# Three PSUM banks instead of two for the transposed probabilities of a latent-attention stage

## The chip, the cores and the metric

The kernel runs on one core of one Trainium2 chip. The metric is the device time of one launch in microseconds (us), the median of three runs. Five engines work side by side, each with its own instruction queue: TensorE (PE; its weight loads are listed apart as PEld), VectorE (DVE), ScalarE (ACT), GpSimd (POOL) and SyncE (SP, which only issues transfers here). They wait for each other through semaphores.

## The reference

One inference step of a two-layer encoder trunk on 1024 prompt tokens, 16 meta tokens and 32 new tokens of a second stream, with a past of 512. Layer 1 is attention with a forget gate ("fox"), layer 2 is latent attention ("mla") with 8 heads. The change touches layer 2 alone. For each head:

```
logits = (q_nope . k_nope + q_rope . k_rope) * MLA_SCALE
logits = where(chunk(key) <= chunk(query), logits, NEG)
p      = softmax(logits)
o      = p @ v                      # then o * silu(gate), and one output projection over all heads
```

Everything is float32. A float32 product is made as three passes of rounded halves (hi x hi, hi x lo, lo x hi), so each operand of a product is split into a rounded part "hi" and a rest "lo" before TensorE reads it.

## The kernel before

The program runs the fox layer, then a stage of latents and projections, then the eight latent heads (from 860 us to about 1198 us of the profiled execution), then the output projection with the final norm. The change lies in the eight heads, in the function `latent_attention`.

A head has eight query tiles i = 0 to 7 of 128 queries. For a tile:

1. `scores(h, i)` on PE writes the logits into the score banks, PSUM banks 0 to 2. Tiles 0 to 2 use bank 0, tiles 3 to 6 use banks 0 and 1, and only tile 7 (`mla_pieces`) uses banks 0, 1 and 2, a third of the 1044 keys in each. There are five matmuls to a piece: three passes (L85 to L87) and two of the rotary part (L2515, L2516).
2. `row_max(h, i)` on DVE (L2874) reads the score banks, adds the mask, writes the masked logits to SBUF and takes the row's extreme. It raises `max_done`; the next tile's scores wait for that.
3. `exp(h, i)` on ACT (L2732), then `rescale(h, i)` on DVE (reciprocal L2882, scaling L2885), which raises `probs_ready`.
4. `turn_probs(h, i, groups)` on PE (L2529) transposes the probabilities in blocks of 128 keys, up to four blocks to a group, one PSUM bank to a group. Tiles 0 to 2 have one group, tiles 3 to 6 two, tile 7 three (4, 4 and 1 blocks).
5. `turn_probs` on ACT (L2740) copies the group out of PSUM as the rounded part `pT_hi`; then `turn_probs` on DVE (L2897) subtracts that from the PSUM bank to make `pT_lo`. Only this second reader frees the bank (`turn_free`).
6. `values(h, j)` on PE multiplies a pair of tiles 2j and 2j+1 with the values. It waits until all groups of the odd tile are freed.

The helper class `Uses` numbers all groups in order and deals them out to banks in turn: the n-th group gets bank n mod 2, here PSUM bank 3 or 4 (`PT = bank[3:5]`). A head has 14 groups. Before a group, PE waits for the semaphore of its bank, `turn_free[b]`, which says that the group two before has been read by DVE.

The order of work on each engine is written out by hand. On PE, around the end of a head:

```
i = 6:  scores(h,7)    key_chunk(h+1,0)  values(h,2)  [value blocks]  turn_probs(h,6, both groups)
i = 7:  scores(h+1,0)  turn_probs(h,7, first two groups)  key_chunk(h+1,1)
        turn_probs(h,7, last group)  key_chunk(h+1,2)
i = 0:  scores(h+1,1)  values(h,3)  [value blocks]  turn_probs(h+1,0) ...
```

On DVE, at the same place: `rescale(h,7)`, `gated`, the subtractions of tile 6, `row_max(h+1,0)`, the subtractions of the first two groups of tile 7, `rescale(h+1,0)`, `key_chunk(h+1,1)`, the subtraction of the last group, `key_chunk(h+1,2)`. On ACT: the copies of tile 6, the first two copies of tile 7, `exp(h+1,0)`, `key_chunk(h+1,1)`, the last copy, `key_chunk(h+1,2)`. The last head has no next head; parts of the output projection (`end_product`) stand between its last steps, and ACT and POOL split the weights and the outputs of the earlier heads (`end_o`) for it at the same time. SP issues the loads of those outputs once PE has finished head 7's last gate chunk; ACT rounds them and POOL subtracts behind that.

A gate projection (`gate_chunk`, 24 matmuls) stands after the transpositions of tiles 1, 3 and 5 in heads 1 to 6, and after those of tiles 0, 1 and 2 in head 7; in head 0 all of the gate is done ahead. In even heads, blocks of the value projection (`value_block`) stand before the transpositions of tiles 0, 2, 4 and 6 (of tiles 0, 3 and 5 in head 0).

Of the kernel before, what the change touches and what calls it, by code (L numbers as in the profile page):

```python
# [27 lines left out]
HEADS = 8  # L28
# [46 lines left out]
def prob_groups(i):  # L75

    blocks = list(range(i + 2))
    return [blocks[n:n + 4] for n in range(0, len(blocks), 4)]


def three_pass(pe, out, terms, start=True, stop=True):

    n = len(terms)
    for k, (lh, ll, rh, rl) in enumerate(terms):
        pe.matmul(out, lh, rh, start=start and k == 0, stop=False)  # L85
        pe.matmul(out, lh, rl, start=False, stop=False)  # L86
        last = pe.matmul(out, ll, rh, start=False, stop=stop and k == n - 1)  # L87
    return last
# [1457 lines left out]
def projection_order():  # L1546

    order = [("K", 0, c) for c in range(3)] + [("G", 0, c) for c in range(3)]
    for h in range(HEADS):
        for i in range(8):  # L1550
            if i == 6 and h + 1 < HEADS:
                order += [("K", h + 1, 0)]
            order += [("V", h // 2, b) for b in value_blocks(h, i)]
            order += [("G", h, c) for c in gate_due(h, i)]
            if i == 7 and h + 1 < HEADS:
                order += [("K", h + 1, c) for c in (1, 2)]
    return order


def latent_attention(nc, m, dram):  # L1560


    bank = m.bank
    PT, O, PJ = bank[3:5], bank[5], bank[6:8]
    ident = m.ident
    KC, KQ = KV_LORA // P, Q_LORA // P
    PAIRS = HEADS // 2
# [7 lines left out]
    c_parts = [(KEY0, KEY_FIRST + W3), (KEY_FIRST + W3, KEY_FIRST + 2 * W3), (KEY_FIRST + 2 * W3, KEYS)]  # L1575

    proj = Uses(projection_order(), 2)
    turn = Uses([(h, i, g) for h in range(HEADS) for i in range(8) for g in range(len(prob_groups(i)))], 2)
    rounded = Uses([u for u in projection_order() if u[0] != "G"], 1)

    with ExitStack() as st:
# [5 lines left out]
        def sem(name):  # L1587
            sems.append(nc.alloc_semaphore("mla_" + name))
            return sems[-1]
# [77 lines left out]
        kw_first, g_first, own_turned, own_taken, own_beside = sem("kw_first"), sem("g_first"), sem("own_turned"), sem("own_taken"), sem("own_beside")  # L1667
        proj_full, proj_free = [sem("proj_full0"), sem("proj_full1")], [sem("proj_free0"), sem("proj_free1")]
        proj_rounded = sem("proj_rounded")
        turn_full, turn_free = [sem("turn_full0"), sem("turn_full1")], [sem("turn_free0"), sem("turn_free1")]  # L1670
        turn_rounded = sem("turn_rounded")
        scores_full, max_done, exp_done, probs_ready, inv_done = sem("scores_full"), sem("max_done"), sem("exp_done"), sem("probs_ready"), sem("inv_done")
        out_full, out_ready, out_stored = sem("out_full"), sem("out_ready"), [sem("out_stored0"), sem("out_stored1")]
# [777 lines left out]
        def _(pe):  # L2451
# [36 lines left out]
            def scores(h, i):  # L2488
                n = 8 * h + i
                first, pieces, w, used = mla_pieces(i)  # L2490
                if i == 0:
                    pe.wait_ge(query_split, h + 1)
                    b, nth = proj.bank(("K", h, 0)), proj.nth(("K", h, 0))
                    pe.wait_ge(proj_free[b], nth + 1)
                    pe.wait_ge(rope_loaded[h % 2], 32 * (h // 2) + 32)
                    if h == 0:
                        pe.wait_ge(k_split, 1)
                if i == 2:
                    for c in (1, 2):
                        b, nth = proj.bank(("K", h, c)), proj.nth(("K", h, c))  # L2500
                        pe.wait_ge(proj_free[b], nth + 1)
                if n:
                    pe.wait_ge(max_done, n)
                else:
                    pe.wait_ge(s_exp_done, 1)
                if n == 3:
                    pe.wait_ge(s_exp_done, 2)
                qc = SMALL + P * i
                for p in range(pieces):
                    out = bank[p][:, 0:w]  # L2510
                    k0 = first + p * w - KEY_FIRST
                    three_pass(pe, out, [(query_hi[:, qc:qc + P], query_lo[:, qc:qc + P], key_hi[:, k0:k0 + w], key_lo[:, k0:k0 + w])],
                               stop=False)
                    c0 = first + p * w - KEY0
                    pe.matmul(out, rope_q[h % 2][:, qc:qc + P], rope_k_hi[:, c0:c0 + w], start=False, stop=False)  # L2515
                    last = pe.matmul(out, rope_q[h % 2][:, qc:qc + P], rope_k_lo[:, c0:c0 + w], start=False, stop=True)  # L2516
                last.then_inc(scores_full, 1)

            def turn_probs(h, i, groups):
                n = 8 * h + i  # L2520
                pe.wait_ge(probs_ready, n + 1)
                if n == 1:
                    pe.wait_ge(zeroed, 1)
                for g, blocks in list(enumerate(prob_groups(i)))[groups]:
                    b, nth = turn.bank((h, i, g)), turn.nth((h, i, g))
                    if nth:
                        pe.wait_ge(turn_free[b], nth)
                    for s, k in enumerate(blocks):
                        last = pe.transpose(PT[b][:, P * s:P * s + P], probs[n % 2][:, P * k:P * k + P], ident[:, :])  # L2529
                    last.then_inc(turn_full[b], 1)  # L2530
# [123 lines left out]
            for h in range(HEADS):  # L2654
                for i in range(8):
# [22 lines left out]
                    if i % 2:  # L2678
                        turn_probs(h, i, TURNS_FIRST)
# [539 lines left out]
```

## Time and profile before

| | |
|---|---|
| device time, median of 3 runs | 1304.0 us (1303.35 to 1304.68) |
| device time of the profiled execution | 1304.28 us |
| its span, first to last instruction | 1302.5 us |
| mean granted TensorE clock | 0.995 of full speed |
| PE busy | 1274.2 us, 98% |
| weight loads (PEld) busy | 1237.2 us, 95% |
| DVE busy | 707.5 us, 54% |
| POOL busy | 505.3 us, 39% |
| ACT busy | 442.4 us, 34% |

The span is what the profile shows; the device time of the same execution is 1.78 us longer (launch and end). A line of the timeline gives the start, the time taken, the engine, the line of the kernel, the operation, what is written and read, the shape, how many instructions are merged in the line (x8), and in brackets how long the engine stood idle before it and what ended that. Matmuls overlap: the start of the weight load (PEld) is the sharper mark of where PE stands.

### The profile page before, as it was taken

Reading aid. Unit: us, or ns where it says so; the run is one execution under the profiler, and the core shown is the slowest. Engines: PE = TensorE matmul, PEld = TensorE weight load, DVE = VectorE, ACT = ScalarE, POOL = GpSimd, SP = SyncE. Lnnn points to the kernel's source line nnn. Section 1 sums busy time; section 2 is a strip of 40 time slices with the busy share of each in tenths; the row PEclk is TensorE's granted clock in tenths of the full one; section 3 lists DMA queues with packets and bytes.
Section 4 is the critical chain, followed back from the end, with each engine's and each line's share of the span. In section 5 each row is a group of like instructions: output and inputs, shape, how many; then the busy total and the mean of one; then the engine's idle time right before and its main releaser. Section 6 shows DMA issues by size and latency. Waiting matters only on the chain. (4 is left out here: it accounts for less than half of the span.)

```text
span 1302.5 us, 21542 instructions
## 1 busy us (share of the span) xinstructions
PE 1274.2 (98%) x8582; PEld 1237.2 (95%) x8582; DVE 707.5 (54%) x1386; ACT 442.4 (34%) x866; POOL 505.3 (39%) x543
## 2 busy tenths in 40 slices
PE   9999999999999999999999999999999999999997
PEld 8999999999999999989999999889999999998997
DVE  7457462456345453475343289456665666667145
ACT  7324232223222232243114233244443444336211
POOL 0344433525162425243674756431122122137422
PEclk9999999999999999999999999999999999999998
DMA  7231222222131312042523128912211211114412
GB/s 246 74 112 46 78 64 84 70 70 78 50 102 40 97 54 66 26 155 100 182 87 116 53 70 268 289 51 68 59 44 53 76 51 47 51 58 170 164 53 84
DMA packets 55507, 120.66 MB, mean 93 GB/s; under 512 B 12512, under 2 KB 30432, under 8 KB 55152
## 3 DMA queue, kind: packets, MB, share of 16 engines
q1 hardware_dynamic: 52400, 109.88, 25.4%
q0 software_dynamic: 2432, 8.78, 2.5%
q8 instruction: 68, 1.11, 0.4%
q10 hardware_dynamic: 576, 0.63, 0.2%
q14 instruction: 31, 0.25, 0.1%
HBM read 80.57 MB, written 35.89 MB: 89 GB/s over the span
## 5 line engine op out<-in xcount | busy, mean ns | idle before, releaser
L85 PE MATMUL psum<-act,fox_slot_hi 128*128 128x358 f32 (+1 forms) x552 | 183.5, 332 | 1.5 <-DVE act L1057 1.5
L86 PE MATMUL psum<-act,fox_slot_hi 128*128 128x358 f32 (+1 forms) x552 | 180.2, 326 | 0.0
L87 PE MATMUL psum<-act,fox_slot_lo 128*128 128x358 f32 (+1 forms) x552 | 180.0, 326 | 0.0
L1398 POOL TENSOR_SCALAR fox_rows<-fox_f_keys,fox_f_query 128x144 f32<-128x144 f32 (+3 forms) x64 | 51.6, 806 | 185.4 <-PE psum L723 182.2
L85 PEld LDWEIGHTS psum<-act,fox_slot_hi 128*128 128x128 f32 x552 | 104.1, 189 | 2.8 <-issue 2.2
L86 PEld LDWEIGHTS psum<-act,fox_slot_hi 128*128 128x128 f32 x552 | 104.2, 189 | 0.0
L87 PEld LDWEIGHTS psum<-act,fox_slot_lo 128*128 128x128 f32 x552 | 104.1, 189 | 0.0
L912 ACT ACTIVATE fox_rows<-fox_rows,fox_neg_max 128x144 f32<-128x144 f32 (+3 forms) x64 | 50.6, 791 | 103.2 <-DVE fox_neg_max L1147 102.3
L934 ACT ACTIVATE fox_pT_hi<-psum 128x512 fp32r<-128x512 f32 (+3 forms) x112 | 52.4, 504 | 92.9 <-PE psum L723 92.7
L85 PE MATMUL psum<-fox_slot_hi,act 128*128 128x256 f32 (+1 forms) x288 | 81.1, 282 | 0.0
L87 PE MATMUL psum<-fox_slot_hi,act 128*128 128x256 f32 (+1 forms) x288 | 81.0, 281 | 0.0
L86 PE MATMUL psum<-fox_slot_lo,act 128*128 128x256 f32 (+1 forms) x288 | 81.0, 281 | 0.0
L2740 ACT ACTIVATE mla_pT_hi<-psum 128x512 fp32r<-128x512 f32 (+3 forms) x112 | 52.5, 504 | 62.2 <-PE psum L2529 61.3
L1179 DVE TENSOR_TENSOR fox_pT_lo<-psum,fox_pT_hi 128x512 fp32r<-128x512 f32 (+3 forms) x112 | 60.7, 572 | 20.6 <-ACT fox_pT_hi L934 19.6
L1384 POOL TENSOR_TENSOR fox_slot_lo<-fox_stage,fox_slot_hi 128x1024 fp32r<-128x1024 f32 x28 | 69.6, 2485 | 2.3
L2897 DVE TENSOR_TENSOR mla_pT_lo<-psum,mla_pT_hi 128x512 fp32r<-128x512 f32 (+3 forms) x112 | 60.6, 571 | 14.7 <-ACT mla_pT_hi L2740 13.9
L85 PE MATMUL psum<-act,mla_g_hi 128*128 128x358 f32 (+1 forms) x192 | 64.3, 335 | 0.0
L85 PE MATMUL psum<-end_o_hi,end_w_hi 128*128 128x408 f32 (+1 forms) x192 | 63.4, 330 | 0.0
L85 PE MATMUL psum<-mix_o_hi,w_hi 128*128 128x358 f32 (+1 forms) x192 | 62.8, 327 | 0.0
L86 PE MATMUL psum<-act,mla_g_hi 128*128 128x358 f32 (+1 forms) x192 | 62.6, 326 | 0.0
L87 PE MATMUL psum<-act,mla_g_lo 128*128 128x358 f32 (+1 forms) x192 | 62.5, 326 | 0.0
L86 PE MATMUL psum<-mix_o_lo,w_hi 128*128 128x358 f32 (+1 forms) x192 | 62.5, 325 | 0.0
(417 smaller groups left out, 3931.8 us busy)
## 6 DMA issues: line engine op xcount, KB each, us to landing
out<-fox_key SPq DMA_DIRECT2D x8, 536.0 KB, 2.7
mix_resid<-in_xT SPq DMA_DIRECT2D x8, 536.0 KB, 3.8
resid_b<-mix_resid SPq DMA_DIRECT2D x8, 536.0 KB, 2.9
q_nope<-mla_nope SPq DMA_DIRECT2D x8, 536.0 KB, 4.8
mla_query<-q_nope SPq DMA_DIRECT2D x8, 536.0 KB, 3.9
mla_end_y<-resid_b SPq DMA_DIRECT2D x8, 536.0 KB, 6.7
fox_f_keys<-f_cum SPq DMA_DIRECT2D x8, 520.0 KB, 4.2
fox_stage<-in_fox_wg SPq DMA_DIRECT2D x8, 512.0 KB, 3.7
```

Source lines behind the costliest of these rows:

```text
L85: pe.matmul(out, lh, rh, start=start and k == 0, stop=False)
L86: pe.matmul(out, lh, rl, start=False, stop=False)
L87: last = pe.matmul(out, ll, rh, start=False, stop=stop and k == n - 1)
L912: act.activation(row, row, ACT.Exp, scale=-1.0, bias=neg_max[:, n % 4:n % 4 + 1], accum_out=row_sum[:, n % 4:n % 4 + 1]).then_inc(exp_done, 1)
L934: act.activation(pT_hi[:, k:k + n, P * (i % 2):P * (i % 2) + P], PT[b][:, 0:P * n].rearrange("p (a b) -> p a b", b=P), ACT.Copy).then_inc( ...
L1179: dve.tensor_tensor(pT_lo[:, k:k + n, cols], PT[b][:, 0:P * n].rearrange("p (a b) -> p a b", b=P), pT_hi[:, k:k + n, cols].bitcast(F32), A ...
L1384: pool.tensor_tensor(lo, src, hi.bitcast(F32), ALU.subtract).then_inc(job_split, 1)
L1398: chain(pool.tensor_scalar(row[:, KEY_META:KEY_META + live], f_keys[h % 2][:, 0:live], 1.0, f_query[:, i + 1, h:h + 1], ALU.mult, ALU.add))
L2740: act.activation(pT_hi[:, k:k + n, P * (i % 2):P * (i % 2) + P], PT[b][:, 0:P * n].rearrange("p (a b) -> p a b", b=P), ACT.Copy).then_inc( ...
L2897: dve.tensor_tensor(pT_lo[:, k:k + n, cols], PT[b][:, 0:P * n].rearrange("p (a b) -> p a b", b=P), pT_hi[:, k:k + n, cols].bitcast(F32), A ...
```

## The change

The transposed groups rotate through three banks: 3, 4 and 2. Bank 2 is the third score bank, which only the scores of tile 7 write. Two waits on PE keep the two uses apart. Before the third piece of tile 7's scores, PE waits until all groups that used bank 2 before tile 6 of this head are freed. Before a group of tile 6 or 7 that falls on bank 2, PE waits until DVE has read tile 7's scores (`max_done`). Nothing else moves: order, shapes, number of transpositions, copies and subtractions are the same.

```diff
-    PT, O, PJ = bank[3:5], bank[5], bank[6:8]
+    PT, O, PJ = [bank[3], bank[4], bank[2]], bank[5], bank[6:8]
...
-    turn = Uses([(h, i, g) for h in range(HEADS) for i in range(8) for g in range(len(prob_groups(i)))], 2)
+    turn = Uses([(h, i, g) for h in range(HEADS) for i in range(8) for g in range(len(prob_groups(i)))], 3)
...
-        turn_full, turn_free = [sem("turn_full0"), sem("turn_full1")], [sem("turn_free0"), sem("turn_free1")]
+        turn_full, turn_free = [sem(f"turn_full{n}") for n in range(3)], [sem(f"turn_free{n}") for n in range(3)]
...
                 for p in range(pieces):
                     out = bank[p][:, 0:w]
                     k0 = first + p * w - KEY_FIRST
+                    if p == 2:
+                        pe.wait_ge(turn_free[2], sum(turn.bank(use) == 2 for use in turn.at if use < (h, 6, 0)))
...
                     b, nth = turn.bank((h, i, g)), turn.nth((h, i, g))
                     if nth:
                         pe.wait_ge(turn_free[b], nth)
+                    if b == 2 and i >= 6:
+                        pe.wait_ge(max_done, 8 * h + 8)
```

A head has 14 groups, so the rotation starts one bank later (two groups further, modulo three) in each head, and the pattern repeats every three heads. Called by the number in the new list (0, 1, 2 for PSUM banks 3, 4, 2), the five groups of tiles 6 and 7 fall on 0, 1 / 2, 0, 1 in heads 0, 3, 6; on 2, 0 / 1, 2, 0 in heads 1, 4, 7; and on 1, 2 / 0, 1, 2 in heads 2 and 5.

## Rows read from the trace of the kernel before

**Rows 1.** The page's first part: busy time of each engine, share, instructions.
```profile
PE 1274.2 (98%) x8582; PEld 1237.2 (95%) x8582; DVE 707.5 (54%) x1386; ACT 442.4 (34%) x866; POOL 505.3 (39%) x543
```
**Rows 2.** Who waited for whom, PE, longest total first: us, times, longest.
```profile
PE psum L2529 <- DVE mla_pT_lo L2897: 5.1, 8, 1.8
```
**Rows 3.** Timeline, weight loads on PE, from head 0 into head 1.
```profile
884.13 0.90 PEld L2529 LDWEIGHTS psum<-ident,mla_probs 128*128 128x128 f32 x8
...
885.47 0.19 PEld L2516 LDWEIGHTS psum<-mla_rope_k_lo,mla_rope_q 128*128 128x128 f32 x1
...
886.31 0.95 PEld L2529 LDWEIGHTS psum<-ident,mla_probs 128*128 128x128 f32 x8 [0.65 <-issue]
...
887.23 0.19 PEld L85 LDWEIGHTS psum<-mla_c_hi,mla_kw_hi 128*128 128x128 f32 x1
...
887.98 0.19 PEld L87 LDWEIGHTS psum<-mla_c_hi,mla_kw_lo 128*128 128x128 f32 x1
...
888.44 0.14 PEld L2529 LDWEIGHTS psum<-ident,mla_probs 128*128 128x128 f32 x1 [0.27 <-issue]
...
889.81 0.19 PEld L2515 LDWEIGHTS psum<-mla_rope_k_hi,mla_rope_q 128*128 128x128 f32 x1
...
889.93 0.19 PEld L2516 LDWEIGHTS psum<-mla_rope_k_lo,mla_rope_q 128*128 128x128 f32 x1
...
890.13 0.19 PEld L85 LDWEIGHTS psum<-mla_pT_hi,mla_value_hi 128*128 128x128 f32 x1
```
**Rows 4.** Timeline, DVE and ACT, the same stretch.
```profile
884.28 0.77 DVE L2885 TENSOR_SCALAR mla_probs<-mla_probs,mla_row_inv 128x1044 f32<-128x1044 f32 x1
...
884.87 1.09 ACT L2740 ACTIVATE mla_pT_hi<-psum 128x512 fp32r<-128x512 f32 x2 [1.28 <-PE psum L2529]
...
885.50 1.29 DVE L2897 TENSOR_TENSOR mla_pT_lo<-psum,mla_pT_hi 128x512 fp32r<-128x512 f32 x2
...
886.71 0.30 DVE L2874 CUSTOM_DVE_ANT_0 mla_probs<-psum,mla_mask 128x144 f32<-128x144 f32 x1
...
887.00 1.14 ACT L2740 ACTIVATE mla_pT_hi<-psum 128x512 fp32r<-128x512 f32 x2 [1.05 <-PE psum L2529]
...
887.63 1.29 DVE L2897 TENSOR_TENSOR mla_pT_lo<-psum,mla_pT_hi 128x512 fp32r<-128x512 f32 x2 [0.62 <-ACT mla_pT_hi L2740]
...
888.03 0.41 ACT L2732 ACTIVATE mla_probs<-mla_probs,mla_neg_max 128x144 f32<-128x144 f32 x1
...
888.84 0.15 DVE L2882 RECIPROCAL mla_row_inv<-mla_row_sum 128x1 f32<-128x1 f32 x1
...
889.67 0.28 DVE L2897 TENSOR_TENSOR mla_pT_lo<-psum,mla_pT_hi 128x128 fp32r<-128x128 f32 x1
```
**Rows 5.** Instructions of line L2897: ns min/median/max, first and last start.
```profile
L2897 DVE TENSOR_TENSOR mla_pT_lo<-psum,mla_pT_hi x112: 278/680/693, 861.8 to 1197.9; 128x512 fp32r<-128x512 f32 x64, 128x256 fp32r<-128x256 f32 x16, 128x384 fp32r<-128x384 f32 x16, 128x128 fp32r<-128x128 f32 x16
```
**Rows 6.** Timeline, idle before weight loads: tile 3 of head 1, tile 7 of head 6.
```profile
903.83 0.14 PEld L2529 LDWEIGHTS psum<-ident,mla_probs 128*128 128x128 f32 x1 [0.18 <-DVE mla_pT_lo L2897]
...
1148.39 0.95 PEld L2529 LDWEIGHTS psum<-ident,mla_probs 128*128 128x128 f32 x8 [0.65 <-issue]
```
**Rows 7.** Timeline, head 0 from tile 5's subtractions to tile 7's row maximum.
```profile
877.96 1.16 DVE L2897 TENSOR_TENSOR mla_pT_lo<-psum,mla_pT_hi 128x512 fp32r<-128x512 f32 x2 [1.06 <-ACT mla_pT_hi L2740]
...
878.91 0.19 PEld L85 LDWEIGHTS psum<-mla_key_hi,mla_query_hi 128*128 128x128 f32 x1
...
880.72 0.19 PEld L85 LDWEIGHTS psum<-mla_c_hi,mla_kw_hi 128*128 128x128 f32 x1 [0.98 <-issue]
...
880.85 1.23 DVE L2874 CUSTOM_DVE_ANT_0 mla_probs<-psum,mla_mask 128x1044 f32<-128x1044 f32 x1
```
**Rows 8.** Timeline, head 7 (the last), tiles 5 and 6.
```profile
1179.98 1.85 DVE L2885 TENSOR_SCALAR mla_probs<-mla_probs,mla_row_inv 128x784 f32<-128x784 f32 x1
...
1182.54 0.75 PEld L2529 LDWEIGHTS psum<-ident,mla_probs 128*128 128x128 f32 x7 [2.18 <-DVE mla_probs L2885]
...
1182.68 1.09 DVE L2874 CUSTOM_DVE_ANT_0 mla_probs<-psum,mla_mask 128x912 f32<-128x912 f32 x1
```

## The prediction

> **What bounds the kernel now.** I read the page's first part, then PE's waits, then the weight loads that stand idle in the latent heads, then the timeline around them. The page says that PE is busy 98% of the span [rows 1]: whatever shortens this kernel must take idle time from PE, and there are only 28.3 us of it in all (1302.5 less 1274.2). PE's list of waits is headed by the line that the change aims at: the transpositions waited 5.1 us for DVE's subtractions, 8 times, 1.8 us at most [rows 2]. So the prize is some 5 us of 1304, 0.4%. A measurement here can tell about 0.2%, 2.6 us, from no change.
>
> The timeline shows where the waits stand. PE turns the two groups of tile 6 from 884.13 on (eight loads in 0.90 us, 0.11 each), issues the scores of the next head's tile 0 (last load 885.47 + 0.19 = 885.66), and then has nothing: tile 7's first group needs the bank of tile 6's first group. ACT copies that from 884.87, DVE subtracts from 885.50 [rows 3, 4]; one such subtraction takes 0.68 us [rows 5], so the bank is free at 886.18, and PE loads at 886.31, 0.13 later. PEld was idle 0.65 us. The rows to transpose were ready long before, at 884.28 + 0.77 = 885.05 [rows 4]. After the next key chunk the single block of tile 7's last group meets the same: 0.27 us idle before 888.44 [rows 3], until the bank of tile 7's first group is free (887.63 + 0.68 = 888.31, and again 0.13 more). Both gaps return at the end of heads 0 to 6, seven times, with 0.65 and 0.26 to 0.28 us; the last of the large ones stands at 1148.39 [rows 6]. A third gap, 0.18 us, stands before the second group of tile 3 in heads 1, 3 and 5 [rows 6]. The 1.8 us wait is another matter: it lies in head 7 [rows 8].
>
> **The change, part by part.** *Tile 7, first two groups.* With three banks the first group takes the bank that neither group of tile 6 uses. It can load at 885.66; four loads of 0.11 end at 886.10. The second group needs the bank of tile 6's first group, which is free for PE at 886.31 as before. It ends at 886.31 + 0.44 = 886.75, where PE now goes on at 887.23. Gain 0.48 us per head; 0.21 us of the gap stays.
>
> *Tile 7, last group.* It takes the bank of tile 6's second group, freed at 885.50 + 1.29 = 886.79 [rows 4], while PE reaches it at about 887.7. The 0.27 us goes: 0.48 + 0.27 = 0.75 us by the next key chunk.
>
> *What is late next.* `values(h, 3)` loads at 890.13; with the gain it would like 889.38. It waits for the subtraction of tile 7's last group, 889.67 + 0.28 = 889.95 now [rows 3, 4]. How far does that move? DVE's row maximum of the next head's tile 0 stays at 886.71 to 887.01, since it follows the subtractions of tile 6. ACT starts tile 7's copies 0.66 us after PE's second set of loads began plus 0.03 (886.31 to 887.00, 0.69): the first group's now at 885.66 + 0.69 = 886.35, the second's at 886.31 + 0.69 = 887.00. DVE follows a copy by 0.63 (887.00 to 887.63): the first subtraction at the later of 886.98 and 887.01, the second at about 887.63, where it now starts at 887.63 + 1.29 - 0.68 = 888.24. DVE is 0.61 us earlier. The reciprocal of the next tile follows 0.60 behind that now (888.84); ACT's exp moves from 888.03 to about 887.49, 0.54 earlier, and still is in time. So DVE's last subtraction ends near 889.95 - 0.6 = 889.35, and `values` loads at 889.35 + 0.13 = 889.48: 0.65 us earlier than now. I take 0.64 per head. The bounds are 0.48 (only the first term reaches the values) and 0.75 (all of it). Seven heads: 4.5 us, 3.4 to 5.3.
>
> Behind that I find no wait that gives it back. What follows on DVE (`gated`, the next reciprocal) waits for these values' end, so it moves with PE; the small waits of later tiles, for value blocks and for probabilities, have PE's own products at the head of their chain and move too.
>
> *Tile 3 in heads 1, 3, 5.* The second group no longer shares tile 2's bank: 3 x 0.18 = 0.5 us, 0 to 0.5.
>
> *Head 7, tile 5.* PEld stands idle 2.18 us until 1182.54. The probabilities are ready at 1179.98 + 1.85 = 1181.83, so a free bank lets PE start at about 1181.96, 0.58 earlier. But the next work of PE, tile 7's scores, waits for the row maximum of tile 6, which DVE ends at 1182.68 + 1.09 = 1183.77 [rows 8], and DVE's order before it has nothing that PE hastens. Worth 0, at most 0.58.
>
> *The new wait before the third piece of tile 7's scores* (8 times). Behind it on PE are that piece, the next key chunk and the values. In heads 0, 3 and 6 the last user of bank 2 is tile 5's second group. In head 0 nothing long stands between: DVE ends at 877.96 + 1.16 = 879.12, PE could load at 879.25 and wants 878.91, so 0.34 us is lost; but PE then stands idle 0.98 us before 880.72 for a release by DVE [rows 7], which hides it. In heads 3 and 6 a gate chunk of 24 matmuls lies between; without that cover it would be the same 0.34 each. In the other heads the last user is older. Cost 0, at most 0.7 us.
>
> *The new wait for the row maximum of tile 7* (13 groups). It ends 880.85 + 1.23 = 882.08 [rows 7], tile 6 turns at 884.13 [rows 3]: 2 us of slack, made by a key chunk and the values. Cost 0.
>
> *The 21 waits as instructions.* No row shows one alone. Nearest: `values(h, 3)`, with four or more waits ahead of it, loads 0.20 us after the load before it, where that one came 0.12 after its own predecessor (889.81, 889.93, 890.13) [rows 3]: 0.08 us for all of them together. Below, nothing: the loads of tile 6 at 884.13 also stand behind two waits and show no idle time [rows 3]; above, 21 x 0.08 = 1.7 us. I take 0.01 each, 0.2 us.
>
> Sum: 4.5 + 0.5 - 0.2 = 4.8 us. The profiled execution has a span of 1302.5 us and a time of 1304.28, 0.28 above the median of the runs shown (1304.0). Taken from the median: 1299.2 us.
>
> The Trainium skill (Perfetto Trace Analysis, section Optimizing Tensor Performance) has independent groups rotate through banks so that one's evacuation overlaps the next group's matmuls; taken whole, it would clear every wait on a transposition bank here. The rows say that three banks are one short of that: the second group of tile 7 still meets the bank of tile 6.
>
> **The rivals.** *All waits on the banks go.* If the second group of tile 7 didn't wait, 0.21 us more per head, and if head 7's 0.58 came through too: 7 x (0.75 + 0.21) + 0.5 + 0.6 = 7.8 us, 1296.2. For it: the gap is 0.65 us and regular. Against it: tile 6's first bank is released by a chain (PE, ACT, DVE) that the change doesn't touch.
>
> *Given back within the head.* PE runs ahead, but DVE and ACT, which have the same work, don't follow, and `values(h, 3)` starts where it does now. Then only tile 3's 0.5 us is left, 1303.5. For it: the values now start 0.18 us after the last subtraction ends, so there is no slack at all. Against it: that subtraction hangs on tile 7's copies, which PE starts earlier, and ACT is idle 1.05 us before them [rows 4]. The Trainium skill (TensorE: Matmul & The Clock Gate, section HAM oscillation) tells of a matmul kernel to which double-buffering PSUM gave no further gain, and by that the time would be 1304.0; no run here shows it.
>
> *Slower.* In head 7, POOL's long subtractions for the output projection run beside DVE's scalings, which I take for the reason that those are longer there. One such scaling of 784 columns took 1.85 us [rows 8], one of 1044 columns 0.77 elsewhere [rows 4], so a scaling that falls beside such a POOL operation costs some 1.2 us more (1.85 less 0.77 x 784 / 1044 = 0.58, is 1.27). Head 7 arrives 4.8 us earlier and could fall out differently against POOL. Six more unhidden hits (6 x 1.27 = 7.6 us) would turn the gain into a loss of over 2.6 us: 1306.8. Against it: POOL's work there waits for loads that are issued behind PE's last gate chunk, so both shift alike, and head 7 has only eight scalings.
>
> **How the numbers follow.** The forecast (gain 2.6 to 6.3 us) 0.74; all waits go (over 6.3) 0.06; given back (gain 0 to 2.6) 0.15; slower 0.05. Faster by over 0.2%: 0.74 + 0.06 = 0.80; within: 0.15; slower: 0.05. The terms' own bounds are 3.4 - 1.7 - 0.7 = 1.0 us and 5.3 + 0.5 + 0.6 = 6.4 us. The range takes 1.0 us at the top, 1303.0, which holds most of the given-back case, and at the bottom some way to the first rival, 6.8 us, 1297.2.
>
> **What would show it.** PEld's idle before tile 7's first group falls from 0.65 us to nothing in seven heads; a gap of about 0.2 us appears inside its eight loads; the 0.27 us gaps and tile 3's 0.18 us vanish; `values(h, 3)` starts within 0.2 us of the last subtraction's end; a head's length falls by 0.64 us (0.8 in heads 1, 3 and 5, counted from tile 6 to tile 6); head 7 from its first tile to the end is as long as before. I am wrong if the heads shorten by clearly less than 0.48 us (DVE or ACT didn't follow), if PE waits anew before the third piece of tile 7's scores in heads 3 and 6, or if head 7 grows.

## The result and the profile after

Before 1304.29 us, after 1296.69 us (medians of 10 executions each); the ratio is 0.9941, 95% interval 0.9919 to 0.9962. The change makes the kernel 7.6 us faster, where 4.8 was forecast and 6.8 was the most that the range allowed. The profiled execution after has a span of 1294.6 us and a time of 1296.35.

Heads 0 to 6 went as the steps said. Weight loads of the changed kernel from head 0 into head 1, which answer to [rows 3] (the transpositions have line L2533 now):

```profile
883.68 0.90 PEld L2533 LDWEIGHTS psum<-ident,mla_probs 128*128 128x128 f32 x8
...
885.14 0.46 PEld L2533 LDWEIGHTS psum<-ident,mla_probs 128*128 128x128 f32 x4
...
885.79 0.42 PEld L2533 LDWEIGHTS psum<-ident,mla_probs 128*128 128x128 f32 x4 [0.19 <-DVE mla_pT_lo L2901]
...
887.09 0.14 PEld L2533 LDWEIGHTS psum<-ident,mla_probs 128*128 128x128 f32 x1
...
889.02 0.19 PEld L85 LDWEIGHTS psum<-mla_pT_hi,mla_value_hi 128*128 128x128 f32 x1 [0.15 <-issue]
```

And DVE beside it, for [rows 4] (line L2901 now):

```profile
885.05 1.29 DVE L2901 TENSOR_TENSOR mla_pT_lo<-psum,mla_pT_hi 128x512 fp32r<-128x512 f32 x2
...
886.51 1.30 DVE L2901 TENSOR_TENSOR mla_pT_lo<-psum,mla_pT_hi 128x512 fp32r<-128x512 f32 x2
...
888.56 0.28 DVE L2901 TENSOR_TENSOR mla_pT_lo<-psum,mla_pT_hi 128x128 fp32r<-128x128 f32 x1
```

Read both from tile 6's first load, 884.13 before and 883.68 after. The idle 0.65 us before tile 7 is gone; 0.19 us of it stands inside the eight loads, where the second group meets tile 6's first bank (0.21 was forecast); the 0.27 us before the last block is gone. The values start 5.34 us behind tile 6's first load (889.02 less 883.68), 6.00 before (890.13 less 884.13): 0.66 us sooner, for a forecast of 0.64. They start 0.18 us behind the end of DVE's last subtraction (888.56 + 0.28), as before: DVE, not the bank, sets them. PE's weight loads now wait for DVE's subtractions like this in the list of waits (us, times, longest), where PE's own list had the head of [rows 2]:

```profile
PEld psum L2533 <- DVE mla_pT_lo L2901: 1.3, 7, 0.2
```

Seven waits of 0.18 to 0.19, one at the end of each of heads 0 to 6, are all that is left of them. The new wait before the third score piece shows in head 0, where [rows 7] had 878.91 without idle time and 880.72 with 0.98:

```profile
878.72 0.19 PEld L85 LDWEIGHTS psum<-mla_key_hi,mla_query_hi 128*128 128x128 f32 x1 [0.23 <-DVE mla_pT_lo L2901]
...
880.26 0.19 PEld L85 LDWEIGHTS psum<-mla_c_hi,mla_kw_hi 128*128 128x128 f32 x1 [0.77 <-issue]
```

The 0.23 us lost there come back: the idle time behind is 0.77 us instead of 0.98. From the three transpositions of head 0 to the scores of tile 5 in head 7, before:

```profile
861.56 0.43 PEld L2529 LDWEIGHTS psum<-ident,mla_probs 128*128 128x128 f32 x3
...
1174.21 0.19 PEld L85 LDWEIGHTS psum<-mla_key_hi,mla_query_hi 128*128 128x128 f32 x1 [0.80 <-DVE mla_neg_max L2874]
...
1183.83 0.19 PEld L85 LDWEIGHTS psum<-mla_key_hi,mla_query_hi 128*128 128x128 f32 x1 [0.54 <-DVE mla_neg_max L2874]
```

After, the first of these stands at 861.06:

```profile
861.06 0.44 PEld L2533 LDWEIGHTS psum<-ident,mla_probs 128*128 128x128 f32 x3
```

The program took 312.65 us from there to tile 5's scores before, and 307.72 after (to 1168.78, below): **4.93 us**, all of the change's steps together.

The rest came where nothing was forecast. The two spans differ by 7.9 us: 0.5 ahead of the heads, 4.93 in that stretch, 1.87 from tile 5's to tile 7's scores in head 7, 0.6 behind. The first and the last are no work of the change: two profiles of the kernel before (the second is before_again, below) differ there by 1.4 and 0.7 us. Head 7 is another matter. Weight loads after, from tile 5's scores to tile 7's:

```profile
1168.78 0.19 PEld L85 LDWEIGHTS psum<-mla_key_hi,mla_query_hi 128*128 128x128 f32 x1 [0.80 <-DVE mla_neg_max L2878]
...
1174.96 0.89 PEld L2533 LDWEIGHTS psum<-ident,mla_probs 128*128 128x128 f32 x7
...
1176.53 0.19 PEld L85 LDWEIGHTS psum<-mla_key_hi,mla_query_hi 128*128 128x128 f32 x1 [0.68 <-DVE mla_neg_max L2878]
```

Tile 5's seven loads stand without idle time; [rows 8] had 2.18 us there. This stretch took 7.75 us (1176.53 less 1168.78); before, 9.62 (1183.83 less 1174.21): **1.87 us** more. What stood before it in the kernel before is seen on ACT:

```profile
1175.11 1.10 ACT L1756 ACTIVATE end_o_hi<-end_o 128x1072 fp32r<-128x1072 f32 x1
1177.71 1.10 ACT L1756 ACTIVATE end_o_hi<-end_o 128x1072 fp32r<-128x1072 f32 x1 [1.50 <-DMA end_o<-gated_b]
1178.72 0.94 ACT L2732 ACTIVATE mla_probs<-mla_probs,mla_neg_max 128x784 f32<-128x784 f32 x1
```

The same of after, with DVE's scaling of tile 5:

```profile
1169.62 2.18 ACT L1756 ACTIVATE end_o_hi<-end_o 128x1072 fp32r<-128x1072 f32 x2
1171.90 0.95 ACT L2736 ACTIVATE mla_probs<-mla_probs,mla_neg_max 128x784 f32<-128x784 f32 x1
...
1173.17 0.65 DVE L2889 TENSOR_SCALAR mla_probs<-mla_probs,mla_row_inv 128x784 f32<-128x784 f32 x1
```

Before, ACT's rounding of the second earlier head's output, which stands in its queue ahead of exp(7, 5), waited 1.50 us for its DMA. exp(7, 5) came late, and the scaling behind it took the 1.85 us of [rows 8] instead of 0.65. After, the rounding didn't wait. The scaling's length goes with POOL's subtraction beside it, the second of the earlier heads' outputs before, the first after:

```profile
1178.89 2.51 POOL L1904 TENSOR_TENSOR end_o_lo<-end_o,end_o_hi 128x1072 fp32r<-128x1072 f32 x1
```

```profile
1170.87 2.54 POOL L1904 TENSOR_TENSOR end_o_lo<-end_o,end_o_hi 128x1072 fp32r<-128x1072 f32 x1 [8.44 <-ACT end_o_hi L1756]
```

Both scalings end 0.4 us behind the end of that subtraction (1181.83 and 1181.40; 1173.82 and 1173.41). In all sixteen profiles of the table below, the scaling of tile 5 in head 7 ends 0.42 to 0.43 us behind the subtraction beside which it began, that of tile 6 0.49 to 0.50 and that of tile 7 0.56. So the late load costs by two steps: exp(7, 5) comes late, and its scaling then begins beside POOL's second subtraction instead of at the end of the first. No run takes POOL's work away, so that POOL holds the scaling is inferred from this.

The load is one of seven that SP issues in a row. Before and after, from the view of that line (durations in ns: min, median, max):

```profile
L1972 SPq DMA_DIRECT2D end_o<-gated_b x7: 326/440/1638, 1171.2 to 1175.3; - x7
```

```profile
L1972 SPq DMA_DIRECT2D end_o<-gated_b x7: 327/434/579, 1165.8 to 1168.7; - x7
```

One issue, the second, took 1.64 us. The change edits nothing on SP. So there are two questions: whether the 1.87 us belong to the banks, and what holds up the second issue.

### The profile page after: what moved, and what is told of

It is laid out like the page before. It is cut to its first block and busy times, and to the rows that moved or that the text cites. A ratio compares the mean times of both kernels' runs of the same rounds, so it can differ in the third digit from the quotient of the medians.

```text
span 1294.6 us, 21546 instructions
## 1 busy us (share of the span) xinstructions
PE 1269.6 (98%) x8582; PEld 1235.4 (95%) x8582; DVE 704.1 (54%) x1386; ACT 442.6 (34%) x866; POOL 504.8 (39%) x543
## 5 line engine op out<-in xcount | busy, mean ns | idle before, releaser
L2901 DVE TENSOR_TENSOR mla_pT_lo<-psum,mla_pT_hi 128x512 fp32r<-128x512 f32 (+3 forms) x112 | 60.7, 572 | 10.8 <-ACT mla_pT_hi L2744 10.1
```

The source lines that it names most:

```text
L2901: dve.tensor_tensor(pT_lo[:, k:k + n, cols], PT[b][:, 0:P * n].rearrange("p (a b) -> p a b", b=P), pT_hi[:, k:k + n, cols].bitcast(F32), A ...
```

## The experiments

All lines of this table are from profiles. "Heads" is the stretch from head 0's three transpositions to tile 5's scores in head 7, "head 7" the stretch from there to tile 7's scores; "issue" the longest of the seven issues; "fetch" is when a packet of 16 KB of an instruction queue stands in the trace, against the first of these issues (the second follows it by 0.37 us). Where "heads" begins also differs: between 858.9 and 862.3 us of the span, for kernels with two banks and with three, so a single time tells less than the two stretches.

| kernel | time, median | heads | head 7 | issue | fetch |
|---|---|---|---|---|---|
| before | 1304.29 | 312.65 | 9.62 | 1.64 | +0.4 |
| before_again | 1304.02 | 312.75 | 7.74 | 0.45 | -0.7 |
| head_7_alone | 1303.61 | 312.84 | 10.52 | 1.27 | +0.2 |
| before_round_later | 1302.68 | 312.79 | 7.75 | 1.24 | +0.2 |
| before_one_later | 1301.89 | 312.70 | 7.74 | 0.44 | -1.2 |
| before_21_waits | 1301.48 | 312.79 | 7.74 | 0.49 | -1.9 |
| before_5_us_later | 1305.15 | 316.84 | 7.74 | 0.50 | -5.9 |
| after | 1296.69 | 307.72 | 7.75 | 0.58 | -1.5 |
| after_again | 1297.06 | 307.62 | 7.76 | 0.44 | -1.7 |
| heads_0_to_6 | 1296.89 | 307.54 | 7.75 | 0.48 | -1.6 |
| after_one_later | 1296.00 | 307.57 | 7.74 | 0.55 | -1.6 |
| after_one_later_again | 1297.11 | 307.69 | 7.75 | 0.48 | -1.6 |
| second_on_bank_1 | 1296.15 | 307.48 | 9.51 | 0.92 | -1.9 |
| after_5_us_later | 1300.58 | 311.90 | 9.51 | 0.67 | -5.9 |
| tile_7_first | 1298.88 | 307.99 | 9.98 | 1.78 | +0.4 |
| after_12_fewer | 1294.96 | 306.11 | 10.14 | 1.41 | +0.4 |

**Which heads have three banks.** The two kernels, once more, and between them a kernel for each half:

```diff
-    turn = Uses([(h, i, g) for ...], 3)
+    turn = Dealt([(use, n % (3 if use[0] + 1 < HEADS else 2)) for n, use in enumerate([...])])   # heads_0_to_6
+    turn = Dealt([(use, n % (2 if use[0] + 1 < HEADS else 3)) for n, use in enumerate([...])])   # head_7_alone
```

> The kernel before, unchanged, profiled a second time. The bank theory: TensorE's idle time before the transpositions of tile 5 in head 7 (2.18 us of weight loads in the first profile) is a wait for a PSUM bank and is there again, within 0.2 us, and the end of head 7 stands where it stood. The load theory: that idle time hung on one slow load of an earlier head's output (ScalarE stood idle 1.50 us for it), which is an accident of one execution; here the load lands earlier, the idle time is under 0.5 us, and head 7 is 1 to 2 us shorter. Time against the kernel before: ratio 1.000 within 0.002 by both.

> The changed kernel, unchanged, profiled a second time and timed in more rounds. Both theories: heads 0 to 6 are 0.64 us shorter each (0.8 in heads 1, 3, 5) than in the profile before, as in the first profile after, to 0.05 us. The bank theory: head 7 is again 1.9 us shorter, and the whole gain is 7 to 8 us, ratio 0.994. The load theory: head 7 may come out up to 2 us longer than in the first profile after, and the mean gain is nearer 5 to 6 us, ratio 0.9955.

> Three banks in heads 0 to 6, two banks in head 7. The bank theory: 5.0 us of gain at the start of head 7, and the 2.18 us of idle time before tile 5 in head 7 is back, so the total gain is 5.0 us, ratio 0.9962. The load theory: 5.0 us at the start of head 7, and head 7 goes as the load lands, so that it can gain the same 1.9 us with two banks: ratio 0.994 to 0.996.

> Two banks in heads 0 to 6, three banks in head 7 alone. The bank theory: nothing until head 7, and there 1.9 us, ratio 0.9985. The load theory: nothing until head 7, and in head 7 what the load makes of it, 0 to 1.9 us, the same as the kernel before in its own second profile; ratio 0.998 to 1.000.

Measured: 1304.02, 1297.06 (ratio 0.9958, 0.9944 to 0.9971), 1296.89 (0.9953, 0.9936 to 0.9969) and 1303.61 us (0.9998, 0.998 to 1.0017). The three banks of heads 0 to 6 bring all of the gain that stands clear of noise, those of head 7 none. The profile of the unchanged kernel, taken again, tells more than the times:

```profile
1172.88 0.19 PEld L85 LDWEIGHTS psum<-mla_key_hi,mla_query_hi 128*128 128x128 f32 x1 [0.80 <-DVE mla_neg_max L2874]
...
1180.62 0.19 PEld L85 LDWEIGHTS psum<-mla_key_hi,mla_query_hi 128*128 128x128 f32 x1 [0.68 <-DVE mla_neg_max L2874]
```

It has the short head 7, with two banks everywhere and no idle time before tile 5. And head_7_alone, with three banks there, has the long one:

```profile
1182.63 1.36 PEld L2551 LDWEIGHTS psum<-ident,mla_probs 128*128 128x128 f32 x7 [2.41 <-DVE mla_probs L2907]
```

So the 2.18 us of [rows 8] come and go with the late scaling, in one and the same kernel. A bank holds PE only for their end: before, PE loads 0.71 us behind the scaling's end (1182.54, 1181.83), in head_7_alone 0.05 behind it, and that gains nothing, since tile 7's scores wait for tile 6's row maximum, as the prediction had it. Of 110 executions of the kernel before 31 took 1299.7 to 1302.2 us and 79 more; of 25 of after, after_again and heads_0_to_6, 22 took 1295.0 to 1298.2 and 3 more. These groups are no clean mark of the load: before and before_again (1304.28 and 1300.37 us in their profiles) differ by 1.88 us in head 7, and by 2.1 us ahead of the heads and behind them.

**The rounding that waits, the moment, and the values.** The next four runs took the late load's cost away, moved the whole program by some us, and tried the 0.19 us that are left:

```diff
-    for k in {3: (0, 1), 4: (2, 3), 5: (4, 5), 6: (6,)}.get(i, ()):
+    for k in {3: (0,), 4: (1, 2), 5: (3, 4), 6: (5, 6)}.get(i, ()):      # before_round_later
         round_o(act, k)
...
+    for _ in range(11 if n == 7 and p == 0 else 0):                      # *_5_us_later
+        three_pass(pe, out, [(query_hi[...], query_lo[...], key_hi[...], key_lo[...])])
...
-    PT, O, PJ = [bank[3], bank[4], bank[2]], bank[5], bank[6:8]
+    PT, O, PJ = [bank[3], bank[4], bank[2], bank[1]], bank[5], bank[6:8]  # second_on_bank_1
...
+    turn = Dealt([(use, 3 if use[1:] == (7, 1) else others.bank(use)) for use in [...]])
...
```

> Two banks everywhere, as before; only ACT's roundings of the seven earlier heads' outputs in head 7 are dealt to the tiles as 1, 2, 2, 2 behind tiles 3 to 6, instead of 2, 2, 2, 1, so that the second one no longer stands ahead of exp(7, 5) and has some 4.5 us more until its load must have landed. Theory 'late load' (heads 0 to 6 gave 5.0 us; the rest of the 7.6 us measured is the second load of end_o, which in most executions of the kernel before lands late, so that exp(7, 5) waits behind ACT's rounding): the kernel gets faster by 2 to 3 us, 1301.3 to 1302.3 us, its profile shows no idle before tile 5's transpositions of head 7 (2.18 in the profile of before), and 7.7 us from tile 5's scores to tile 7's. Rival 'banks in head 7': 1304.3 +- 0.5, and the idle before tile 5's transpositions stays.

In its profile the second issue was held up again, yet head 7 was short, with no idle time before tile 5 (loads, and the first product behind the heads):

```profile
1172.92 0.19 PEld L85 LDWEIGHTS psum<-mla_key_hi,mla_query_hi 128*128 128x128 f32 x1 [0.80 <-DVE mla_neg_max L2874]
...
1180.67 0.19 PEld L85 LDWEIGHTS psum<-mla_key_hi,mla_query_hi 128*128 128x128 f32 x1 [0.68 <-DVE mla_neg_max L2874]
...
1195.65 0.19 PEld L85 LDWEIGHTS psum<-end_o_hi,end_w_hi 128*128 128x128 f32 x1 [1.27 <-POOL end_o_lo L1904]
```

In head 7 the late load costs nothing where exp(7, 5) doesn't stand behind it. But the time, 1302.68 us, can't be told from the runs beside it (1303.6; ratio 1.0, 0.999 to 1.001), where 1301.3 to 1302.3 was expected: the edit gives back at least 1.27 us at the end, where the two roundings behind tile 6 make POOL's last part late.

> The kernel before with eleven repeated three-pass products (33 matmuls of 348 columns, 0.16 us apart: 5.3 us) ahead of tile 7's scores of head 0, so that SP issues the seven loads of end_o at about 1176 us of the span instead of 1170 to 1171. Theory 'the moment' (what holds up SP's second issue comes at about 1171.5 us of the span, and the changed kernel is past it by then): the loads are not held up, head 7 is the short one (7.7 us from tile 5's scores to tile 7's), and the time is 1304.3 + 5.3 - 2.5 = 1307 us. Rival 'the banks' (the two banks of heads 0 to 6 themselves make the load late): 1304.3 + 5.3 = 1309.6 us, with the second issue held up by over 1 us in the profile.

> The changed kernel with the same eleven repeated products ahead of tile 7's scores of head 0, so that the seven loads are issued at about 1171 us, when the kernel before issues them. Theory 'the moment': the second issue is held up in most executions, and the time is 1296.9 + 5.3 + 2.5 = 1304.7 us. Rival 'the banks': the loads come in time as in the changed kernel, 1296.9 + 5.3 = 1302.2 us, and the profile shows no idle before tile 5's transpositions of head 7.

The added products took 4.2 us, not 5.3 (heads: 316.84 and 311.90). Before with them took 1305.15 us (1304.24 to 1306.13), that is 1301 and the 4.2: head 7 short, issues of 0.50 us at most, with two banks and no trace of the upper times. After with them took 1300.58, that is 1296.4 and the 4.2, though its loads are issued at 1170.4 us, when before issues them. "The moment" holds for the one and falls for the other; "the banks" the other way round, but for its sign in the profile: the profiled execution of after_5_us_later, its slowest (1302.82 us), has the long head 7. There ACT waited 0.54 us for the load with no issue held up. Between their medians the two kernels differ by 4.57 us.

> The changed kernel with the second group of every tile 7 on the bank of the second score piece, and the other groups rotating over the three banks. Prediction's step: once the banks are free, the values behind tile 7 wait for DVE's last subtraction and not for the transpositions, so a gap of 0.19 us less ahead of tile 7's second group only comes back ahead of the values: 1296.9 +- 0.4 us. Rival (the start of the second group sets the head's end): 7 x 0.19 = 1.3 us less, 1295.6 us.

```profile
885.02 0.90 PEld L2554 LDWEIGHTS psum<-ident,mla_probs 128*128 128x128 f32 x8
...
888.87 0.19 PEld L85 LDWEIGHTS psum<-mla_pT_hi,mla_value_hi 128*128 128x128 f32 x1 [0.30 <-issue]
```

The gap of 0.19 us inside tile 7's loads is gone and 0.15 of it is back before the values (0.30, 0.15 in the changed kernel): heads of 307.48 us, 0.06 to 0.24 less than in the five other profiles with three banks in heads 0 to 6 and no added or missing products, where the rival had 1.3. DVE's last subtraction sets the values, as the prediction had it. The time of 1296.15 lies between the forecast and the rival and decides nothing. This profile, too, has a long head 7 without a held-up issue: ACT waited 0.67 us, and that was enough for the scaling to begin beside POOL's second subtraction:

```profile
1173.03 2.53 POOL L1922 TENSOR_TENSOR end_o_lo<-end_o,end_o_hi 128x1072 fp32r<-128x1072 f32 x1
...
1173.37 2.62 DVE L2910 TENSOR_SCALAR mla_probs<-mla_probs,mla_row_inv 128x784 f32<-128x784 f32 x1
```

In the ten profiles with the short head 7 the scaling of tile 5 begins beside POOL's first subtraction, in the six with the long one beside the second.

**What holds up the issue.** One thing of PE stood beside the second issue wherever that took over 1.2 us. The DMA queues within the 1.7 us of it, in the kernel before (packets, MB, share; then the issues):

```profile
q8 instruction: 1, 0.02, 4.6%
issues: line engine op xcount, KB each, median us to landing
end_o<-gated_b SPq DMA_DIRECT2D x2, 536.0 KB, 5.0
```

It is one packet of 16 KB of instructions, between 1171.5 and 1171.6 us; the issue begins at 1171.56. This queue has 68 such packets in the program, one for some 250 of PE's 17,164 matmuls and weight loads, so I take it for PE's instruction fetch; it is the queue's 63rd packet in all sixteen profiles, those with 5 us of added work too. In before_again it stood at 1169.1 to 1169.2, 0.7 us ahead of the first issue, and in the changed kernel 1.5 ahead. If so, a few instructions more or less on PE should move it; but before, before_again, before_round_later and before_one_later have the same program on PE, and it stands at +0.4, -0.7, +0.2 and -1.2 us there. The edits:

```diff
     pe.wait_ge(probs_ready, n + 1)
+    for _ in range(3 if i == 6 and h + 1 < HEADS else 0):     # before_21_waits
+        pe.wait_ge(max_done, n + 1)
...
-                                   for k in range(last - 1)], stop=False)
+                                   for k in range(last - 1) if (h, j) != (0, 3) or k < 1 or k > 4], stop=False)   # after_12_fewer
...
-    turn = Uses([(h, i, g) for ...], 3)
+    others = Uses([use for use in [...] if use[1:] != (7, 0)], 2)                       # tile_7_first
+    turn = Dealt([(use, 2 if use[1:] == (7, 0) else others.bank(use)) for use in [...]])
```

> The kernel before with 21 waits more on PE, all long fulfilled (three repeated waits for the row maxima ahead of tile 6's transpositions of heads 0 to 6), so that PE's 16 KB instruction fetch (256 instructions of the 17,572 that PE has) comes some 21 instructions, 1.5 us, earlier against SP's seven loads of end_o. In the profiles so far the fetch stood beside SP's second issue where that issue took over 1.2 us (three with two banks), and 1 to 6 us ahead of it where it took 0.44 us. Theory 'the fetch': it now always stands ahead, the loads come in time, and the time falls to that of the short head 7, 1301 us plus at most 1.1 for the waits (21 x 51 ns), with a narrow spread; the profile shows 7.7 us from tile 5's scores of head 7 to tile 7's. Rival 'the banks': 1303.6 to 1304.7 us, head 7 long in most executions.

The trace records the 21 waits as 7 instructions of 51 ns, one per head. The fetch stood 1.9 us ahead, no issue took over 0.49 us, and head 7 was short (1174.71 to 1182.45). The median is 1301.48 us, against 1303.51 of the runs of the kernel before beside it (ratio 0.9986, 0.9972 to 1.0). The interval just reaches 1.0; 10 of its 12 executions took 1299.9 to 1302.2, of the kernel before 7 of the 20 beside it. Waits that wait for nothing moved the odds, and the median by 2 us.

> Two banks as before for all groups but the first of every tile 7, which goes to the score bank. By the prediction's step for tile 7 (the three groups' gaps close, and the values behind them then wait for DVE's last subtraction) heads 0 to 6 give 7 x 0.64 = 4.5 us, and tile 3's gaps of 0.18 us in heads 1, 3 and 5 stay, so that it is 0.5 us behind the changed kernel where the loads of end_o come alike: 1297.4 us, or up to 1300 us where the fetch of instructions falls beside them. Rival (the rotation over all groups matters, since tile 6's two groups still share the banks): under half of the gain, 1300 us or more with the gaps ahead of tile 7's second group still in the profile.

Heads of 307.99 us, 4.7 less than with two banks throughout, for a forecast of 4.5: tile 7's first group alone brings nearly all of it. And this kernel, which gains in heads 0 to 6 what the changed one gains, has the long head 7 (the queues within the 1.9 us of the second issue, and ACT):

```profile
q8 instruction: 1, 0.02, 4.6%
...
1171.10 1.10 ACT L1774 ACTIVATE end_o_hi<-end_o 128x1072 fp32r<-128x1072 f32 x1 [1.72 <-DMA end_o<-gated_b]
```

The time is 1298.88 us: 4 executions at 1295.7 to 1297.7 and 5 at 1298.9 to 1300.4. The profiled one took 1297.66, so the long head 7 stands in the lower group too (its heads began early, at 859.2 us). So free banks in heads 0 to 6 don't by themselves bring the load in time; the fetch on the issue is what this profile shares with that of before.

> The changed kernel without 12 of the matmuls (and their weight loads: 24 instructions) of head 0's last values (the products of key blocks 1 to 4 are left out of tiles 6 and 7's output there), which saves 12 x 0.12 = 1.4 us and puts PE's instruction fetch 24 instructions, 1.9 us, later against SP's seven loads of end_o: beside the second issue, where the kernel before has it. Theory 'the fetch': the second issue takes over 1 us in the profile and head 7 is the long one in most executions, so that the time is 1296.9 - 1.4 + 2.5 = 1298 us, with a spread like that of before. Rival 'the banks' (three banks in heads 0 to 6 keep the load in time): 1295.5 us, narrow.

The kernel leaves out 12 products, so only its time counts. The profiled execution (1298.54 us) is as "the fetch" had it: packet beside the second issue, 1.41 us, head 7 of 10.14. But the other five took 1293.4 to 1295.6, as "the banks" had it, and the median is 1294.96. The place of the fetch sets the odds, and not alone.

> The changed kernel with the second of ACT's roundings in head 7 moved from behind tile 3 to behind tile 4 and one from tile 4 to tile 5 (1, 2, 3, 1), so that exp(7, 5) waits for the first load alone. Theory 'late load': executions in which the load lands late no longer cost anything, so the time is 1296.7 us with none above 1298.5 us (of 25 executions of the changed kernel's form so far, 3 were above 1299). If the third rounding ahead of exp(7, 7) costs what it lasts beyond ACT's idle 0.71 us there (1.05 - 0.71), 0.3 us more.

Measured 1296.0 us (1295.37 to 1297.72, ratio 0.994, 0.9918 to 0.9962): none above 1298.5, as expected. But with 3 in 25 above, six executions of the changed kernel would show none about as often as not, so this tells little.

**The change without the late load.** Last, the pair with the cheaper form of that edit, which leaves the last rounding where it was:

```diff
-    for k in {3: (0, 1), 4: (2, 3), 5: (4, 5), 6: (6,)}.get(i, ()):
+    for k in {3: (0,), 4: (1, 2), 5: (3, 4, 5), 6: (6,)}.get(i, ()):
```

> The kernel before with ACT's roundings in head 7 dealt as 1, 2, 3, 1 behind tiles 3 to 6 instead of 2, 2, 2, 1, so that exp(7, 5) waits for the first load of end_o alone, and the last rounding stays where it was. Theory 'late load': the load is still held up by PE's instruction fetch, but costs nothing, so the time is that of the short head 7, 1300.9 us (the shifted kernel's 1305.15 less its 4.27 us of added work), 2.8 us under the kernel before, with a narrow spread. Rival (part of the 7.6 us comes from the banks in another way): 1303 us or more.

> The same edit on the changed kernel, on the same chip as the kernel above. Theory: 4.8 us below it (7 x 0.64 + 3 x 0.18 less 0.2, the prediction's sum), 1296.1 us. Rival (the whole 7.6 us is the banks'): 1293.5 us or 7 us and more below it.

Before 1301.89 us (1300.05 to 1303.32), after 1297.11 (1295.38 to 1298.12): **4.78 us** (4.0 to 5.9, by resampling the executions), the 4.8 of the forecast; a gain of 7 us and more is excluded. Each kernel is 1 us above its own forecast (1300.9 and 1296.1). The edit takes 2.1 us from the kernel before (1304.01 beside it) and nothing that can be told from the changed one, though it costs both some idle time at the end (0.63 and 0.94 us, below). In the profile of before_one_later no issue was held up, so that a held-up one costs nothing in head 7 is seen in before_round_later alone. The two at tile 7's scores of head 7 and at the first product behind the heads:

```profile
1179.32 0.19 PEld L85 LDWEIGHTS psum<-mla_key_hi,mla_query_hi 128*128 128x128 f32 x1 [0.68 <-DVE mla_neg_max L2874]
...
1193.60 0.19 PEld L85 LDWEIGHTS psum<-end_o_hi,end_w_hi 128*128 128x128 f32 x1 [0.63 <-POOL end_o_lo L1904]
```

```profile
1177.46 0.19 PEld L85 LDWEIGHTS psum<-mla_key_hi,mla_query_hi 128*128 128x128 f32 x1 [0.68 <-DVE mla_neg_max L2878]
...
1191.76 0.19 PEld L85 LDWEIGHTS psum<-end_o_hi,end_w_hi 128*128 128x128 f32 x1 [0.94 <-POOL end_o_lo L1904]
```

## Why the prediction was right about the banks and wrong about the time

*Tile 7 and what is late next*: right. 0.66 us in head 0, with the 0.19 us left over and DVE's last subtraction as the next limit; bank 1 for the second group (second_on_bank_1) only moves the gap to the values.

*Tile 3*: right; the idle 0.18 us of [rows 6] is gone in heads 1, 3 and 5. Heads 0 to 6 gave 4.93 us between the first profiles (forecast 4.8), 5.0 to 5.3 between the other two-bank profiles and the other profiles of after's banks, where no products were added or left out.

*The new waits*: right, none cost time. The third piece's cost 0.23 us in head 0, hidden as written. The further waits of before_21_waits, 7 recorded instructions, left the heads at 312.79 us, within the 312.65 to 312.84 of the other kernels with two banks there: nothing of 0.2 us can be seen, and the far bound of 1.7 is excluded.

*"Worth 0, at most 0.58"* is the step that failed. It took head 7 of one profiled execution for the kernel's head 7 and asked only what the change does to its wait for the bank. What it said of the bank holds: that keeps PE for the last 0.7 us of the gap, and freeing it gains nothing. But [rows 8] were the trail of a late load: the 2.18 us idle, the scaling of 1.85. I put that scaling down to POOL, with which the sixteen profiles agree, and followed it no further up, to the rounding on ACT that waited 1.50 us for DMA and so put exp(7, 5) beside POOL's second subtraction. *Slower* priced six such hits more and none less; one hit less is what came. That most executions of the kernel before carry that cost and few of the changed kernel is inferred from the times and from what the edit of the roundings takes off each. Then it counts as gain: 7.6 - 4.8 = 2.8 us, of which the profile shows 1.87 in head 7 and the edit of the roundings recovers 2.1. No run shows that the banks brought it: head 7 was short with two of them and long with three.

*"POOL's work there waits for loads that are issued behind PE's last gate chunk, so both shift alike"* failed with it. The issues shift alike; when the second load lands does not (4.5 us behind its issue after, 6.1 before), and POOL's second subtraction waits for it through ACT's rounding. *"The 21 waits as instructions"* were costed as time on PE and not as a shift of its instruction stream. As instructions they are fewer: after has 13 + 61 recorded waits at these two lines, where before had 70.

The rival "all waits go" named nearly the measured time (1296.2) for a reason that didn't occur: tile 7's second group still waits. The Trainium skill (Perfetto Trace Analysis, section Optimizing Tensor Performance) has independent groups rotate through banks so that evacuation and matmuls overlap. The trace agrees: the waits for banks went but for that group's 0.19 us. The Trainium skill (TensorE: Matmul & The Clock Gate, section HAM oscillation) tells of one kernel to which double-buffered PSUM gave no further gain. Here a third bank gave 4.78 us.

Open: what sets the place of the fetch, which 4 recorded instructions more (after) or 7 (before_21_waits) seem to move by some 2 us, while one and the same program on PE has it on the issue in two profiles and 0.7 and 1.2 us ahead of the first issue in two; why most executions of after_12_fewer are short; and what made the loads of second_on_bank_1 and after_5_us_later land late (5.2 and 5.1 us behind their issue; 4.4 to 4.9 in the profiles with the short head 7 and no held-up issue) without a fetch beside them (both profiles are the slowest execution of their kernel). No run moves SP's issues alone against the fetch. The executions of the kernel before above 1302.2 us have a median of 1304.5, the others 1301.2: 3.3 us, more than the 1.9 of head 7; the rest, too, is outside the change, as before and before_again show.

## What to carry to other kernels

A stall in a profile of one execution is a fact of that execution: before a step is costed on it, follow its chain up to the end, and when that is a DMA, take a second profile or ask what the edit does to the other executions. Ask, too, beside what an operation falls when it comes late: here half a microsecond of waiting on ACT (0.54 us) put a scaling beside the next subtraction on another engine and cost 1.8. Count an engine's instructions as a place in time: a few waits that cost nothing moved the odds by which a load came late, though how isn't settled. Where one late transfer stands in front of critical work in a queue, move the consumer behind that work, but look what it delays in turn: one form of that edit took 2 us off the kernel before, the other nothing that could be told.

## What the runs showed of the hardware

*A scaling beside a subtraction.* DVE's scaling of 784 columns took 0.63 us in heads 0 to 6, 0.64 to 0.67 us where it began in the last 0.25 us of a subtraction on POOL, and 1.82 to 2.76 us where it began 1.4 to 2.3 us ahead of that one's end; in all sixteen profiles it ended there 0.42 to 0.43 us behind the subtraction's end.

*An instruction fetch beside an issue.* In the five profiles where the 16 KB packet stood beside SP's second issue, that issue took 1.24 to 1.78 us; in the eleven others no issue of the seven took over 0.92, and in nine of them none over 0.58. The second load landed 6.1 to 7.2 us behind its issue in the five, 4.4 to 5.2 in the others. That the one holds up the other is inferred from this and from before_21_waits.

*The clock.* Two profiles of the same kernel differ in a stretch some 150 us ahead of the heads (us; busy time of PE, PEld, DVE, ACT, POOL; granted clock, DMA share, GB/s). Before, and before_again:

```profile
703.00:707.00 4.00, 4.00 (x17) 4.00 (x16) 0.20 (x1) 3.73 (x4) 3.83 (x8) 0.57 0.79 256
```

```profile
703.00:707.00 4.00, 4.00 (x27) 4.00 (x26) 0.42 (x1) 3.51 (x4) 3.83 (x7) 1.00 0.85 249
```

PE's weight loads had stood idle 2.15 us in both, until 701.97 and 701.75. In the one TensorE then fell to its lower level (1.2 GHz) and began 17 matmuls in 4 us, in the other it stayed at 2.4 GHz and began 27. Which of the two comes isn't settled by the kernel: both kernels have profiles of either kind. Two of the six profiles with the long head 7 have such a stretch behind its idle time too: head_7_alone (0.50 granted from 1182.6 to 1186.0 us, behind 2.41 us idle) and after_12_fewer (0.50 from 1177.1 to 1180.5). In head_7_alone the seven loads behind the idle time took 1.36 us, in before 0.75, so a stall there can cost more than it lasts.
